# Shared expert, base stores, attention masks and SSM readout of a transformer block rearranged

## The diff under test

The masks leave TensorE: the maximum on VectorE becomes a `tensor_tensor_reduce` per key head, which adds a mask from SBUF to the scores in PSUM in place and takes the maximum. The modulation chunks that give shift and scale come ahead of the four that give the gates g1 and g2. The readout's first quarter is issued between the last step's turns, its quarter that needs the same scan units follows directly, the other two come last. One of the shared expert's projections moves behind the position matmuls; one-hot matrices have two buffers; the shared down projection of the first four tiles is issued ahead of the last input projection, its banks are 4, 5 and 7 in place of 0 to 3, and the expert tables are built between additions. Base stores of tiles 0 to 3 are issued by ScalarE between its activations, the other twelve by SyncE, with two experts' weights loaded ahead of them and two behind.

```diff
-BASE_BY_ACT = range(0, NTILE - 3, 2)
-BASE_BY_SP = [t for t in range(NTILE) if t not in BASE_BY_ACT]
+BASE_EARLY = range(4)
+BASE_BY_SP = range(4, NTILE)
+DOWN_BANKS = (4, 5, 7)
...
+        oh_p2 = cut(17408, NTILE * P // 2).bitcast(BF16)
         oh_t = cut(18432, NTILE * 2 * NT // 2).bitcast(BF16)
+        oh_t2 = cut(42496, NTILE * 2 * NT // 2).bitcast(BF16)
+        hot_p, hot_t = (oh_p, oh_p2), (oh_t, oh_t2)
...
-        MOD2 = (4, 5, 10, 11, 6, 7, 8, 9)
+        MOD2 = (6, 7, 8, 9, 4, 5, 10, 11)
+        GATE_ROWS = {4: (0, 0), 5: (0, 1), 10: (1, 0), 11: (1, 1)}
+        READ = (0, 2, 1, 3)
...
+        def mask_at(g, kv):
+
+            i = g // 2
+            if len(window(i)) == 3:
+                return P if kv == 0 else 0
+            return 2 * P if i == 0 else 6 * P
...
-            for e in range(RING):
-                load_expert(e)
+            load_expert(0)
+            load_expert(1)
             for n, t in enumerate(BASE_BY_SP):
                 sp.wait_ge(ysh_out, 2 * (t + 1))
                 sp.dma_start(out[t * P:(t + 1) * P, :].rearrange("p (k c) -> p k c", c=P), wide(t))\
                     .then_inc(base_stored, 16)
-                if n < RING - 1:
-                    announce(n)
+                if n in (5, 9):
+                    announce((5, 9).index(n))
+            load_expert(2)
+            load_expert(3)
+            announce(2)
...
-                if n == 3:
+                if n == 5:
...
+            def store_base(t):
+                act.wait_ge(ysh_out, 2 * (t + 1))
+                act.dma_start(out[t * P:(t + 1) * P, :].rearrange("p (k c) -> p k c", c=P), wide(t))\
+                    .then_inc(base_stored, 16)
+
             act.wait_ge(o2_ps, 4 * NPP)
             act.wait_ge(x2_stored, 16 * NPP)
             for tb in range(TB):
+                if tb == TB - 1:
+                    for t in BASE_EARLY:
+                        store_base(t)
...
-            for t in BASE_BY_ACT:
-                act.wait_ge(ysh_out, 2 * (t + 1))
-                act.dma_start(out[t * P:(t + 1) * P, :].rearrange("p (k c) -> p k c", c=P), wide(t))\
-                    .then_inc(base_stored, 16)
...
-                n, at, h = n_keys(g), head_at(g, ab, 0), slice(2 * ab, 2 * ab + 2)
-                step = head_at(g, ab, 1) - at
+                n, h = n_keys(g), slice(2 * ab, 2 * ab + 2)
                 dve.wait_ge(s_ps, 2 * g + ab + 1)
-                src = lines[:, at:at + 2 * step].rearrange("p (k n) -> p k n", n=step)[:, :, 0:n]
                 if g >= 2:
                     dve.wait_ge(es_done, g - 1)
-                link(dve.tensor_reduce(mx[:, g % 2, h], src, AX.X, ALU.max))
+                for kv in range(NKV):
+                    at = head_at(g, ab, kv)
+                    src = lines[:, at:at + n]
+                    ins = dve.tensor_tensor_reduce(out=src, in0=src, in1=maskb[:, mask_at(g, kv):mask_at(g, kv) + n], scale=1.0,
+                                                   scalar=-3.0e38, op0=ALU.add, op1=ALU.max,
+                                                   accum_out=mx[:, g % 2, 2 * ab + kv:2 * ab + kv + 1])
+                link(ins)
...
-                if i < 4:
+                if MOD2[i] in GATE_ROWS:
                     dve.wait_ge(mats_in, 32)
-                    dst = (g1bc if i < 2 else g2bc)[:, (i % 2) * 512:(i % 2 + 1) * 512]
+                    which, half = GATE_ROWS[MOD2[i]]
+                    dst = (g1bc, g2bc)[which][:, half * 512:(half + 1) * 512]
                     tt(dst, PS[1], dst, ALU.add).then_inc(m2_out, 1)
                 else:
                     src = PS[1][:, 0:P].rearrange("p (c j) -> p c j", j=32)[:, :, 0]
-                    tt(mod2[:, 4 * (i - 4):4 * (i - 3)], src, pk("b_mod", 4 * MOD2[i], 4), ALU.add).then_inc(m2_out, 1)
+                    tt(mod2[:, 4 * (MOD2[i] - 6):4 * (MOD2[i] - 5)], src, pk("b_mod", 4 * MOD2[i], 4), ALU.add).then_inc(m2_out, 1)
...
-            oh = oh_t.rearrange("p (t c n) -> p t c n", c=2, n=NT)
             for k in range(TOPK):
-                if k >= 1:
-                    dve.wait_ge(tok_ps, k)
-                tt(oh_p.rearrange("p (t m) -> p t m", m=P), iota_p.unsqueeze(1).to_broadcast([P, NTILE, P]),
+                oh = hot_t[k % 2].rearrange("p (t c n) -> p t c n", c=2, n=NT)
+                if k >= 2:
+                    dve.wait_ge(tok_ps, k - 1)
+                tt(hot_p[k % 2].rearrange("p (t m) -> p t m", m=P), iota_p.unsqueeze(1).to_broadcast([P, NTILE, P]),
...
-                tt(base, PS[d % 4].rearrange("p (k c) -> p k c", c=P), base, ALU.add).then_inc(ysh_out, 1)
-
-            for d in range(2 * NTILE):
+                tt(base, PS[DOWN_BANKS[d % 3]].rearrange("p (k c) -> p k c", c=P), base, ALU.add).then_inc(ysh_out, 1)
+
+            for d in range(8):
+                add_shared(d)
+            experts_of_tiles()
+            for d in range(8, 16):
+                add_shared(d)
+            expert_tables()
+            for d in range(16, 2 * NTILE):
...
-                pe.matmul(far[:, 0:W], q[1], kT[rows[1], k0:k0 + W], start=True, stop=False)
-                pe.matmul(near[:, 0:W], q[0], kT[rows[0], k0:k0 + W], start=True, stop=False)
+                mm = pe.matmul(far[:, 0:W], q[1], kT[rows[1], k0:k0 + W], start=True, stop=True)
+                if not full:
+                    mm = pe.matmul(near[:, 0:W], q[0], kT[rows[0], k0:k0 + W], start=True, stop=True)
+                else:
+                    pe.matmul(near[:, 0:W], q[0], kT[rows[0], k0:k0 + W], start=True, stop=True)
                 if full:
                     pe.wait_ge(c_ps, 2 * (g - 2) + ab + 1)
-                    pe.matmul(shared[:, 512 - P:512], q[1], kT[rows[1], P:2 * P], start=True, stop=True)
-                for side in (near, far):
-                    if full:
-                        o = side[:, 0:4 * P].rearrange("p (a m) -> p a m", m=2 * P)[:, :, 0:P]
-                        m = maskb[:, :].rearrange("p (a m) -> p a m", m=P)
-                    elif i == 0:
-                        o, m = side[:, P:2 * P], maskb[:, P:2 * P]
-                    else:
-                        o, m = side[:, 0:P], maskb[:, 0:P]
-                    mm = pe.matmul(o, identb[:, :], m, start=False, stop=True)
+                    mm = pe.matmul(shared[:, 512 - P:512], q[1], kT[rows[1], P:2 * P], start=True, stop=True)
...
+            def readout(m, sl_):
+
+                ct, a8 = m // 2, m % 2
+                toks = slice(CCTX + ct * P, CCTX + (ct + 1) * P)
+                o = [PS[2 * m + par][:, sl_ * P:(sl_ + 1) * P] for par in range(2)]
+                for par in range(2):
+                    g = 8 * a8 + 2 * sl_ + par
+                    pe.matmul(o[par], U[:, g, toks], M[:, g], start=True, stop=False)
+                for d in range(2):
+                    for ri in range(2):
+                        u = d * UP + 4 * a8 + sl_
+                        last = d == 1 and ri == 1
+                        both = []
+                        for par in range(2):
+                            rows = slice(NS * par, NS * (par + 1))
+                            both.append(pe.matmul(o[par], S[rows, u, ri, ct * P:(ct + 1) * P], R[rows, u, ri],
+                                                  start=False, stop=last))
+                if sl_ == 3:
+                    for mm in both:
+                        mm.then_inc(y_ps, 1)
+
+            def readout_in_drain(s, sl_):
+                if s != NGRP + 1:
+                    return
+                if sl_ == 0:
+                    pe.wait_ge(mats_in, 48)
+                    pe.wait_ge(unit_done, UP + 4)
+                    pe.wait_ge(exp_done, QPK * NGRP)
+                    pe.wait_ge(xr_out, NU)
+                    pe.wait_ge(m2_out, 8)
+                readout(0, sl_)
...
                 turn_p(q, 0)
+                readout_in_drain(s, 0)
...
+            for sl_ in range(4):
+                readout(READ[1], sl_)
...
+            for m in READ[2:]:
                 for sl_ in range(4):
-                    o = [PS[2 * m + par][:, sl_ * P:(sl_ + 1) * P] for par in range(2)]
-                    for par in range(2):
-                        g = 8 * a8 + 2 * sl_ + par
-                        pe.matmul(o[par], U[:, g, toks], M[:, g], start=True, stop=False)
-                    for d in range(2):
-                        for ri in range(2):
-                            u = d * UP + 4 * a8 + sl_
-                            last = d == 1 and ri == 1
-                            both = []
-                            for par in range(2):
-                                rows = slice(NS * par, NS * (par + 1))
-                                both.append(pe.matmul(o[par], S[rows, u, ri, ct * P:(ct + 1) * P], R[rows, u, ri],
-                                                      start=False, stop=last))
-                for mm in both:
-                    mm.then_inc(y_ps, 1)
+                    readout(m, sl_)
...
```

(66 more changed lines are left out.)

## The program it belongs to

```python
p = modulate(rms_norm(h, norm1_g), sh1, sc1) @ w_in
conv_x, conv_b, conv_c, u, q, k, v = split(p)
y_conv = short_conv_mixer(conv_x, conv_b, conv_c, conv_w)
y_ssm = ssm_mixer(u, uc, ...)            # scan in two directions, readout, gelu, gated linear unit
y_att = window_attention(q, k, v, k_ctx, v_ctx, sink)
mix = concatenate([y_conv, y_ssm, y_att]) @ w_out
h_mid = h + g1 * mix
h_new = h_mid + g2 * moe_ffn(modulate(rms_norm(h_mid, norm2_g), sh2, sc2), ...)

def window_attention(...):               # 8 heads of 64, 2 key heads, window +-128, 256 context keys
    s_win = where(|qpos - kpos| <= 128, q k^T * scale, NEG_INF)
    p = softmax([s_win, s_ctx, sink])
    return p_win @ v + p_ctx @ v_ctx

def moe_ffn(t, ...):                     # 2048 tokens, 32 experts of width 128, 4 per token
    scores = sigmoid(t @ router_w)
    idx = top_k(scores + router_bias, 4)
    y = sum over the chosen experts of gate * (silu(t @ w_gate) * (t @ w_up)) @ w_down
    return y + (silu(t @ w_sh_gate) * (t @ w_sh_up)) @ w_sh_down
```

## The kernel as it stood

| what | before |
|---|---|
| median of 3 runs (lowest, highest) | 1892.72 us (1887.59, 1892.88) |
| profiled execution, its own time | 1889.27 us |
| its span | 1887.4 us |
| TensorE busy over the span | 1782.4 us (94%) |
| VectorE, ScalarE, GpSimd busy | 961.8, 532.2, 545.3 us |
| mask matmuls (L1914) busy, 128 rows | 24.7 us |
| maxima (L1382), 64 rows | 93.3 us, mean 1458 ns |
| two-operand VectorE pass, 128x512 f32 from PSUM and SBUF | 0.69 us |
| matmuls of a late half step: masks start, next operation starts | 709.41, 709.64 us |
| last product with V ends, readout starts | 851.46, 854.76 us |
| readout's last matmul group starts | 884.21 us |
| selection in bf16 ends, position matmuls start | 1174.53, 1179.76 us |
| VectorE's three waits for the token matmuls | 2.73, 2.35, 1.84 us |
| first and second expert tile's turns start | 1264.77, 1272.07 us |

### One profiled run, no edit

One profiled execution on the slowest core, in us unless ns is written; L12 is line 12 of the kernel. 1 busy time (PEld: TensorE's weight loads), 2 busy tenths in 40 slices (PEclk: granted clock), 3 DMA queues, 4 the chain that ended last, 5 costly groups with the idle time before them and its releaser, 6 DMA issues.

```text
span 1887.4 us, 27342 instructions
## 1 busy us (share of the span) xinstructions
PE 1782.4 (94%) x9193; PEld 1218.7 (65%) x9193; DVE 961.8 (51%) x1875; ACT 532.2 (28%) x1346; POOL 545.3 (29%) x678
## 2 busy tenths in 40 slices
PE   5899999999989999989999998989989999999997
PEld 2767777777656666657444444437767777777775
DVE  7744334333357888982212124774444445555554
ACT  2201111110145566651112223003323223323322
POOL 0197000000144546550000000012433454444452
PEclk8999999999989999999999998999999999999999
DMA  9315000000163320013112122088888898889740
GB/s 370 105 56 160 26 25 26 23 28 1 43 229 109 109 73 19 28 61 143 33 46 90 45 89 73 1 289 247 263 240 237 235 259 226 254 248 262 177 120 1
DMA packets 93603, 239.28 MB, mean 127 GB/s; under 512 B 14304, under 2 KB 44000, under 8 KB 88736
## 3 DMA queue, kind: packets, MB, share of 16 engines
q0 software_dynamic: 31408, 98.86, 20.3%
q1 hardware_dynamic: 48352, 132.37, 19.7%
q10 hardware_dynamic: 13712, 6.31, 1.2%
HBM read 174.03 MB, written 79.71 MB: 134 GB/s over the span
## 4 chain that ended last, share of the span: by engine, by line
PE 74%; DMA 11%; DVE 7%; issue 3%; ACT 2%; SPq 1%; POOLq 1%; POOL 1%; ACTq 0%; DVEq 0%
PE banks L1708 12%; PE banks L2059 12%; PE banks L2207 11%; DMA out<-arena 9%; PE banks L1841 5%; PE banks L2215 5%; PE banks L1928 4%; PE banks L1941 3%; PE banks L1856 3%; DVE arena L1017 3%; PE banks L2181 3%; PE banks L2120 2%; PE banks L1902 1%; PE banks L2133 1%; PE banks L1895 1%
## 5 line engine op out<-in xcount | busy, mean ns | idle before, releaser
L2207 PE MATMUL banks<-arena 128*128 x1520 | 348.4, 383 | 0.0
L2207 PEld LDWEIGHTS banks<-arena 128*128 128x128 f32 x1520 | 285.1, 193 | 35.6 <-issue 0.3
L744 POOL DMA_INDIRECT out<-arena x95 | 152.2, 1602 | 323.2 <-DMA out<-arena 204.9
L1708 PE MATMUL banks<-arena 128*128 128x256 f32 x1056 | 233.9, 382 | 3.5 <-issue 1.9
L1017 DVE TENSOR_TENSOR arena<-arena 128x256 f32<-128x256 f32 (+9 forms) x344 | 229.3, 695 | 14.9 <-PE banks L2140 6.9
L2059 PE MATMUL banks<-arena 128*128 128x512 f32 x512 | 224.8, 594 | 0.0
L1708 PEld LDWEIGHTS banks<-arena 128*128 128x128 f32 x1056 | 201.0, 192 | 31.2 <-issue 2.3
L979 ACT ACTIVATE arena<-banks,mod,scale 128x128 f32<-128x128 f32 x380 | 142.8, 455 | 225.7 <-PE banks L2181 189.7
L2215 PE MATMUL banks<-arena 128*128 x380 | 178.7, 593 | 0.5 <-ACT arena L987 0.5
L1017 DVE TENSOR_TENSOR arena<-banks,arena 128x512 f32<-128x512 f32 (+2 forms) x101 | 56.4, 563 | 223.0 <-PE banks L2059 168.6
L2059 PEld LDWEIGHTS banks<-arena 128*128 128x128 f32 x512 | 95.4, 190 | 112.3 <-issue 109.9
(11 more groups left out here) (259 smaller groups left out, 2202.5 us busy)
## 6 DMA issues: line engine op xcount, KB each, us to landing
arena<-in_w_exp SPq DMA_DIRECT2D x32, 1536.0 KB, 9.6
arena<-in_w_mod SPq DMA_DIRECT2D x12, 2048.0 KB, 9.4
arena<-in_x SPq DMA_DIRECT2D x16, 1024.0 KB, 5.0
x_d<-arena SPq DMA_DIRECT2D x8, 1024.0 KB, 4.0
arena<-in_w_in SPq DMA_DIRECT2D x2, 3072.0 KB, 17.4
tab_d<-arena POOLq DMA_DIRECT2D x16, 288.0 KB, 2.8
arena<-tab_d POOLq DMA_DIRECT2D x16, 288.0 KB, 3.2
out<-arena SPq DMA_DIRECT2D x9, 512.0 KB, 17.6
```

The source lines that it names most:

```text
L744: pool.indirect_dma_start(out, bass.IndirectOffsetOnAxis(ap=tok_idx[:, n:n + 1], axis=0), yo[:, n % HOLD], None, bounds_check=SEQ - 1, oob ...
L1708: mm = pe.matmul(bank, w_in[:, k, col:col + P], xnT[:, b % 2, k], start=(k == 0), stop=(k == KD - 1))
L2207: mm = pe.matmul(PS[4 + n % 2][:, 0:2 * EF], xT[:, n % 2, k], w, start=(k == 0), stop=(k == KD - 1))
```

## Expected

Up to the router the kernel was taken as bound by TensorE with small waits, the expert loop as TensorE's. Terms of -5, -4, -10, -5, -6 and -2 sum to -32 us: 1860 us from 1892.7, range 1848 to 1875.

## Measured

Faster: a run takes 1.5% less time than it did.

The changed kernel takes 1862.2 us (median of 4, 1856.1 to 1865.32) against 1890.15 us for the kernel before, timed beside it (median of 4, 1887.49 to 1892.88). The ratio is 0.9848, with a 95% interval of 0.9816 to 0.988: 28.7 us less (0.0152 x 1890.15).

The account below looks back on a forecast made before the run.

Parts of the forecast that it names:

- Modulation order: forecast -5: Second attention step: taking the b_mod chunks last removes a 4.93 us stop of VectorE, and TensorE with it: -5 us.
- Masks: forecast -4: Attention half steps: TensorE loses two mask matmuls each, but VectorE becomes the nearer bound and takes most of it: -4 us.
- 15 us as what TensorE could give: Mask matmuls in attention: about 0.23 us less per half step on TensorE, 64 x 0.23 = 15 us at most.
- the 8.8 us of a step: Attention: VectorE's work was to rise from 8.4 to 8.8 us of a 9.3 us step.
- The estimate of 0.83 us for a masked pass: Attention on VectorE: each of two masked passes over 640 columns takes 0.83 us, +0.2 us with the gap per half step.
- Readout: forecast -10: Readout: one quarter, 6.9 us, goes into the last attention step's holes, another into the 3.29 us VectorE wait: -10 us.
- Routing and the start of the experts: forecast -5, -6 and -2: Router: TensorE's own gaps, -5 us; SyncE stores end a 6.20 us wait for ScalarE, -6; earlier base stores, -2.
- the 2 us: Expert loop: earlier base stores ease the first gathers and scatters: -2 us.
- The other side, slow masked passes: Attention: masked maximum at half speed, 1.5 us a pass; VectorE sets steps over 11 us, kernel 1912 us; slower: chance 0.05.

## Afterwards

### Why the forecast held, and where its terms were off

The forecast was 1860 us, 32 us less. Measured were 1862.2 us, 28.7 us less. The sum came out close partly by luck: its terms were off by 2 to 4 us each, two too small and two too large, and it had no term for TensorE's clock.

**Main cause.** The gain comes from four places of about the same size, and only one of them is TensorE work taken away. With one part of the change alone the kernel was 9.8 us faster (routing, shared expert and stores; 95% interval 6.2 to 13.4), 7.4 (modulation order; 3.8 to 10.8), 6.8 (masks; 4.0 to 9.6) and 5.7 (readout; 2.1 to 9.4), together 29.7. The masks' part is work: alone, it took 9.5 us off TensorE's busy time between the first and the last SSM drive (the matmuls that drive a scan unit, from the third attention step to the one behind the last scores), and 8.7 us off that stretch. The other three take waits out of TensorE's way, and with some of the waits goes time at a lower granted clock behind them: 0.61 for 7 us behind the stop for b_mod, 0.50 in the readout's first two pieces, 0.72 at the start of the experts (1264 to 1282 us). Outside that stretch the whole change saved 28.4 us, 13.2 of them TensorE's idle time and 15.2 its busy time; some 2 us of the latter are work taken away or moved, and the other 13 or so (an estimate, the rest of the 15.2) are the same matmuls at a higher clock. The clock of whole executions agrees: it rose from 0.972 to 0.979 (median 0.976) to 0.981 to 0.983 (0.982), and 0.6% of 1880 us is 11 us (an estimate). The fall of 24.9 us in TensorE's busy time thus mixes masks and clock; that it is close to the 24.7 us listed for the mask matmuls, and to the gain, is chance.

**Modulation order: forecast -5, measured -7.4.** The chunks that give the gates need the load of b_mod, and they now come last. The forecast counted the 4.93 us that VectorE waited for that load. It left out that TensorE, idle with it, came back at a mean granted clock of 0.61 over the next 7 us; with the order alone changed that stretch is at 1.00. The price of this stop was its length and the slow time behind it. The interval of the runs (3.8 to 10.8 us) would allow the forecast; the stages, 7.1 us shorter up to the last drive, speak for the larger number.

**Masks: forecast -4, measured -6.8.** The forecast took 15 us as what TensorE could give, and said that VectorE, at 8.8 us of a step, would take most of it. Both steps were off, and their errors partly cancel. With the masks alone moved, TensorE's busy time fell by 0.16 us a half step and not 0.23, 9.5 us over 30 steps, and 8.7 of it was gained: TensorE's idle time grew by 0.8 us, so VectorE took at most that, though it was busy 95% of the late steps. VectorE does reach the 8.8 us of a step (of 9.24), and in the whole change it or something else takes more: the six late pairs of steps shrink from 112.7 us to 110.9, with the masks alone to 109.5, and TensorE's idle time between the drives is 13.5 us, against 10.0 before, 11.2 with the order alone changed and 10.8 with the masks alone. Why the parts cost more together there was not tested. The estimate of 0.83 us for a masked pass was nearly met: the 112 passes over 640 columns took 0.846 us on average (the page's 829 ns mixes in passes over 512), and each brings a read of the accumulator, 0.14 us, mostly hidden behind the next pass. In the kernel before, two-operand passes from PSUM and SBUF take 425 ns over 256 columns and 691 over 512; carried on in a straight line they give 824 ns for 640 (an estimate). The masked pass took 3% more.

**Readout: forecast -10, measured -5.7.** This is the term that failed most, and the one forecast that lies outside the interval of its runs (2.1 to 9.4 us). "One quarter goes into the holes of the last attention step, another into the wait" took two things for free. The R matrices had not landed when the first piece's turn came: TensorE waited 2.29 us for them, and in the changed kernel the first piece then took 3.2 us in place of 1.73. And the holes, TensorE's idle times between that step's turns, were 1.93 us in all (0.84 + 0.76 + 0.33 in the trace before), not the 6.9 of a quarter, with a wait of 3.29 us behind them and 2.8 us that two pieces lost at a granted clock of 0.50: 8.0 us at most. With the first piece one turn later, the wait was 0.26 us and the stretch from the last drive to the transposes 34.4 us, against 37.8 with the change and 41.7 before. So a better place for one call is worth 3.4 us of that stretch; in the whole time (1859.0 against 1862.2 us) it can't be told from scatter.

**Routing and the start of the experts: forecast -5, -6 and -2, measured -9.8 for all three.** Up to the first expert tile 4.1 us went, 1.8 of them idle time of TensorE and 2.3 busy time (granted clock 0.96 before, 0.98 now). The forecast had the token list come some 9 us earlier; it came 3.2 us earlier, 60.0 us behind the first shared projection in place of 63.2, as VectorE now waited 8.96 us for the last token matmuls. TensorE is busy for 92.86 of 97.3 us there, so that its own gaps counted and not the list, as forecast. At the start of the experts, the gap between the first two tiles' turns fell from 7.3 to 2.5 us, 4.8 in place of 6; a wait of 1.49 us for ScalarE's first activations stays, when its stores have long been issued. With ScalarE issuing seven stores again it was held 27.32 us, TensorE's wait for it was 4.87 us, and the kernel lost 8.7 us; a late signal for the first expert's weights, 2.94 us, had a share in that. Gathers: the changed kernel still waits 10.5 us for rows, against 12.1, and kernels without any change there waited 8.1 to 12.8 us, so the 2 us can't be told from scatter.

**The other side, slow masked passes, did not come:** a pass took 0.85 us, not 1.5.

### What to carry to other kernels

The listed busy time of small matmuls was not what they cost: the masks were listed with 24.7 us, their starts gave 15, without them TensorE's busy time between the drives fell by 9.5, and the kernel gained 6.8. The busy time of the whole engine was no measure of work either: it fell by 10.5 us with the same matmuls, the mean granted clock at 0.980 in place of 0.976. Count a stop of TensorE with the stretch behind it, and read the clock there: it was 0.61 for 7 us behind the stop for b_mod, and 1.00 behind the 2.38 us wait of the readout alone. Work put into the holes of another stage starts when its last operand lands (the readout's first piece waited 2.29 us for R), so read the landing time of each operand first, and add up the holes. A queue that also computes should not issue large stores into a DMA as loaded as here: seven held ScalarE for 29.97 us, and with seven in place of four the changed kernel lost 8.7 us. Give them to an engine that has nothing else to do, with weight loads that are needed later behind them.

### What the runs showed of the hardware

- Most stores were slow to issue with the DMA full. Of seven stores of 512 KB that ScalarE issued behind four loads of weights (DMA share 1.02 between 1240 and 1260 us), two took 0.54 and 0.65 us to issue, the third 11.45 and the others 2.9 to 3.4; with short waits for their data between them, they held ScalarE for 29.97 us. With two loads beside them it was 27.32 us, the longest single store 9.87. Four stores ahead of the weights took 0.54 to 0.65 us each; the 5.69 us they span are mostly waits for their data. These four landed after 3.7 to 4.0 us, the seven of the kernel before after 12.6 to 20.4.

```profile
L971 ACTq DMA_DIRECT2D out<-arena x7: 542/3113/11452, 1240.3 to 1266.9; - x7
```

- A stop of 4.91 us on TensorE was followed by 7 us at a mean granted clock of 0.61, which is 2.7 us lost (an estimate, 7 x 0.39); without the stop the whole kernel was 7.4 us faster.
- Two masked passes with maximum on 640 fp32 columns in PSUM take 1.71 us to the next operation, against 1.53 for the plain maximum of the same 1280: the mask costs VectorE 0.18 us, where TensorE's busy time lost 0.16.
- TensorE's busy time fell as the clock rose: with only the order of the modulation chunks changed, and the same matmuls, it went from 1782.4 to 1771.9 us, the mean granted clock from 0.976 to 0.980. One readout piece took 3.2 us at 0.50 and 1.73 at 1.00.
